# A mixer woven into a stream of expert rows: ScalarE's and VectorE's mixer steps placed four slots later, four-slot-earlier scores for the prompt

## The diff under test

TensorE's own mixer steps stay where they are. All steps of the sample's mixer on ScalarE and VectorE (`lru`), and all that follows on any engine (output projections, residuals, norms, turns, first queries), get a slot number larger by `LEAD = 4`. The border `LENT`, up to which the ring has 8 places, moves by four slots too. The scores of the prompt's units 33 to 39 of layer 0 are issued by TensorE four slots before the first slot of the unit ahead of them, instead of in it.

```diff
-LENT = SPAN - 64
+LENT = SPAN - 60
+LEAD = 4
...
# ScalarE
-                    sample_lru = lru(lambda n, what: SAMPLE + 9 + 16 * n + {"xp": (4, 6), "gt": (9, 12), "sig": (14, 16),
+                    sample_lru = lru(lambda n, what: SAMPLE + 9 + LEAD + 16 * n + {"xp": (4, 6), "gt": (9, 12), "sig": (14, 16),
                                                                           "ex": (17, 19), "sq": (20, 21)}[what[0]][what[1]], 0)
...
-                    yield SPAN - 41
+                    yield SPAN - 41 + LEAD
                     root_mean_square(5)
...
# VectorE
-                    yield from lru(lambda n, what: SAMPLE + 9 + 16 * n + {"conv": (6, 9), "mix": (18, 20), "scan": (22, 23),
+                    yield from lru(lambda n, what: SAMPLE + 9 + LEAD + 16 * n + {"conv": (6, 9), "mix": (18, 20), "scan": (22, 23),
                                                                          "y": (22, 24)}[what[0]][what[1]], 0)
-                    yield SPAN - 42
+                    yield SPAN - 42 + LEAD
                     residual(5, qp)
...
# TensorE
                     yield from lru(lambda n, what: SAMPLE + 9 + 16 * n + what // 3, 0)
                     for k in range(KD):
-                        yield SPAN - 48 + k // 2 + (1 if k >= 6 else 0)
+                        yield SPAN - 48 + LEAD + k // 2 + (1 if k >= 6 else 0)
...
-                        base = SPAN - 39 + 16 * b
+                        base = SPAN - 39 + LEAD + 16 * b
...
                     nxt = u + 1 if u + 1 < UNITS else None
-                    if nxt is not None and s == route_steps(u)[0] == 0:
+                    ahead = (g + LEAD) // TOPK + 1
+                    if (g + LEAD) % TOPK == 0 and HEADS * SB < ahead < HEADS * NB:
+                        scores(ahead)
+                    if nxt is not None and s == route_steps(u)[0] == 0 and not HEADS * SB < nxt < HEADS * NB:
                         scores(nxt)
```

More of the change, by code:

```diff
@@ L1681, in background @@
                     load_keys(HEADS + 1)
-                    sample_lru = lru(lambda n, what: SAMPLE + 9 + 16 * n + {"xp": (4, 6), "gt": (9, 12), "sig": (14, 16),
+                    sample_lru = lru(lambda n, what: SAMPLE + 9 + LEAD + 16 * n + {"xp": (4, 6), "gt": (9, 12), "sig": (14, 16),
                                                                           "ex": (17, 19), "sq": (20, 21)}[what[0]][what[1]], 0)
                     yield from with_prompt_keys(then_layer(sample_lru))
-                    yield SPAN + 7
+                    yield SPAN + 7 + LEAD
                     root_mean_square(8)
-                    yield SPAN + 10
+                    yield SPAN + 10 + LEAD
                     store_turned(8, qp)
@@ L1690, in background @@
                     rows_for(1, 1)
-                    yield SPAN + 13
+                    yield SPAN + 13 + LEAD
                     store_first(15, 3)
@@ L1750, in then_layer @@
                     yield from sample_lru
-                    yield SPAN - 41
+                    yield SPAN - 41 + LEAD
                     root_mean_square(5)
-                    yield SPAN - 38
+                    yield SPAN - 38 + LEAD
                     store_turned(5, acc[1])
-                    yield SPAN - 35
+                    yield SPAN - 35 + LEAD
                     store_first(12, 0)
-                    yield SPAN - 25
+                    yield SPAN - 25 + LEAD
                     root_mean_square(6)
-                    yield SPAN - 22
+                    yield SPAN - 22 + LEAD
                     store_turned(6, qp)
-                    yield SPAN - 19
+                    yield SPAN - 19 + LEAD
                     store_first(13, 1)
-                    yield SPAN - 9
+                    yield SPAN - 9 + LEAD
                     root_mean_square(7)
-                    yield SPAN - 6
+                    yield SPAN - 6 + LEAD
                     store_turned(7, qp)
-                    yield SPAN - 3
+                    yield SPAN - 3 + LEAD
                     store_first(14, 2)
@@ L2111, in background @@
                                               0.0, None, ALU.mult).then_inc(pads, 1)
-                    yield from lru(lambda n, what: SAMPLE + 9 + 16 * n + {"conv": (6, 9), "mix": (18, 20), "scan": (22, 23),
+                    yield from lru(lambda n, what: SAMPLE + 9 + LEAD + 16 * n + {"conv": (6, 9), "mix": (18, 20), "scan": (22, 23),
                                                                          "y": (22, 24)}[what[0]][what[1]], 0)
-                    yield SPAN - 42
+                    yield SPAN - 42 + LEAD
                     residual(5, qp)
-                    yield SPAN - 40
+                    yield SPAN - 40 + LEAD
                     norm(5)
-                    yield SPAN - 26
+                    yield SPAN - 26 + LEAD
                     residual(6, qp)
-                    yield SPAN - 24
+                    yield SPAN - 24 + LEAD
                     norm(6)
-                    yield SPAN - 10
+                    yield SPAN - 10 + LEAD
                     residual(7, qp)
-                    yield SPAN - 8
+                    yield SPAN - 8 + LEAD
                     norm(7)
-                    yield SPAN + 6
+                    yield SPAN + 6 + LEAD
                     residual(8, qp)
-                    yield SPAN + 8
+                    yield SPAN + 8 + LEAD
                     norm(8)
```

## The computation

```python
def _odd_mixer(h, w_in, w_out, cw, cb, w_a, b_a, w_x, b_x, lam, h0f, h0b):
    gate, xr = jnp.split(h @ w_in, 2, axis=-1)
    xc = _centred_dwconv(xr, cw, cb).astype(jnp.float32)
    hf, sf = _rglru(xc, w_a[0], b_a[0], w_x[0], b_x[0], lam[0], h0f)
    hb, sb = _rglru(jnp.flip(xc, axis=1), w_a[1], b_a[1], w_x[1], b_x[1], lam[1], h0b)
    y = (hf + jnp.flip(hb, axis=1)) * jax.nn.gelu(gate.astype(jnp.float32))
    return y.astype(h.dtype) @ w_out, sf, sb
# _rglru: r, i = sigmoid(x @ w_a + b_a), sigmoid(x @ w_x + b_x); a = exp(-8 softplus(-lam) r)
#         u = sqrt(1 - a*a) * (i * x);  h_t = a_t h_{t-1} + u_t
# _peer, per block of 128 tokens and head: scores against 2 x 128 keys, top 16 of each side, top 16 of
# the sums -> eidx, g;  act = gelu(u[eidx] . x);  out += sum_k (g * act)_k * v[eidx_k]
```

## Baseline

| | us |
|---|---|
| time, median of 3 (lowest, highest) | 4012.05 (4009.86, 4012.24) |
| the profiled execution, its own time | 4009.97 |
| its span in the profile | 4008.3 |
| PE busy | 2926.3 (73%) |
| DVE busy | 2960.5 (74%) |
| ACT busy | 1195.0 (30%) |
| POOL busy | 1512.8 (38%) |
| DMA | mean 372 GB/s over the span |

### One profiled run, no edit

The page is one execution under the profiler, slowest core; times in us unless marked ns, Lnnn a source line. Parts: engine busy times, 40 slices in busy tenths (PEclk is TensorE's granted clock), DMA queues, the critical chain, the costliest instruction groups (busy, mean ns, idle before and its releaser), DMA issues.

```text
span 4008.3 us, 46854 instructions
## 1 busy us (share of the span) xinstructions
PE 2926.3 (73%) x15434; PEld 1018.7 (25%) x15434; DVE 2960.5 (74%) x7554; ACT 1195.0 (30%) x2888; POOL 1512.8 (38%) x1313
## 2 busy tenths in 40 slices
PE   8999877766767767667997877676767767766665
PEld 5764522111211111112332321212122112321111
DVE  3433478888787878887676778787887878788776
ACT  3322322222122212134764231334242422123111
POOL 0000034444544454443223344444434434444442
PEclk9999988887978778778998887787778878777767
DMA  4138389999999999999879999999999999999997
GB/s 166 43 144 348 134 294 426 427 426 427 426 422 424 413 416 421 421 415 348 322 285 377 357 396 426 425 422 410 424 400 425 418 420 419 426 406 426 426 423 318
DMA packets 228515, 1492.26 MB, mean 372 GB/s; under 512 B 25644, under 2 KB 48988, under 8 KB 55608
## 3 DMA queue, kind: packets, MB, share of 16 engines
q0 software_dynamic: 184640, 1342.34, 81.3%
q1 hardware_dynamic: 36656, 135.89, 8.7%
q10 hardware_dynamic: 6984, 11.14, 0.8%
HBM read 1485.91 MB, written 3.37 MB: 372 GB/s over the span
## 4 chain that ended last, share of the span: by engine, by line
DMA 27%; DVE 23%; PE 22%; issue 11%; ACT 5%; POOL 1%; DVEq 1%; ACTq 0%; POOLq 0%
DMA early<-in_uv,trunk_index 14%; DMA trunk_ring<-in_uv,trunk_index 13%; PE trunk_acc L2273 11%; DVE trunk_ring L1918 3%; DVE trunk_diag L1927 3%; DVE early L1918 2%; PE trunk_qp L2230 2%; PE trunk_qp L2181 2%; PE trunk_qp L2310 1%; DVE trunk_onehot L1893 1%; DVE trunk_onehot L1889 1%; DVE trunk_pick L1896 1%; DVE trunk_work L1854 1%; PE trunk_acc L2310 1%; PE trunk_q L2223 1%
## 5 line engine op out<-in xcount | busy, mean ns | idle before, releaser
L2273 PE MATMUL trunk_acc<-trunk_ring,trunk_diag 64*64 64x512 f32 x5896 | 1016.7, 783 | 582.6 <-DVE trunk_diag L1927 561.6
L1398 POOL DMA_INDIRECT trunk_ring<-in_uv,trunk_index x737 | 865.6, 1174 | 1186.6 <-PE trunk_acc L2273 1056.6
L1918 DVE CUSTOM_DVE_ANT_0 trunk_ring<-trunk_ring,HY 128x1024 f32<-128x1024 f32 x737 | 899.3, 1222 | 277.7 <-DMA trunk_ring<-in_uv,trunk_index 264.0
L2273 PE MATMUL trunk_acc<-early,trunk_diag 64*64 64x512 f32 x4344 | 737.3, 769 | 435.6 <-DVE trunk_diag L1927 410.7
L1398 POOL DMA_INDIRECT early<-in_uv,trunk_index x543 | 635.0, 1169 | 871.0 <-PE trunk_acc L2273 816.8
L1486 ACT ACTIVATE trunk_acts<-trunk_dots 128x1 f32<-128x1 f32 x1280 | 256.0, 202 | 2285.6 <-DVE trunk_dots L1918 2284.4
L1918 DVE CUSTOM_DVE_ANT_0 early<-early,HY 128x1024 f32<-128x1024 f32 x543 | 662.2, 1221 | 205.5 <-DMA early<-in_uv,trunk_index 196.6
L2273 PEld LDWEIGHTS trunk_acc<-trunk_ring,trunk_diag 64*64 64x64 f32 x5896 | 199.0, 158 | 1286.4 <-DVE trunk_diag L1927 1126.2
L1927 DVE TENSOR_SCALAR trunk_diag<-trunk_halves,trunk_acts,trunk_gate 128x64 f32<-128x64 f32 x1200 | 372.3, 310 | 63.6 <-ACT trunk_acts L1486 63.3
L2273 PEld LDWEIGHTS trunk_acc<-early,trunk_diag 64*64 64x64 f32 x4344 | 142.9, 155 | 945.9 <-DVE trunk_diag L1927 819.8
L2230 PE MATMUL trunk_qp<-HT,trunk_wbuf 128*128 128x512 f32 x448 | 268.3, 682 | 0.0
(11 more groups left out here) (379 smaller groups left out, 3114.3 us busy)
## 6 DMA issues: line engine op xcount, KB each, us to landing
att_wm<-in_w_mod SPq DMA_DIRECT2D x20, 2048.0 KB, 11.2
trunk_wbuf<-in_w_q SPq DMA_DIRECT2D x24, 1024.0 KB, 9.0
trunk_wbuf<-in_w_lru SPq DMA_DIRECT2D x16, 1024.0 KB, 25.0
trunk_ring<-in_uv,trunk_index POOLq DMA_INDIRECT x737, 16.8
early<-in_uv,trunk_index POOLq DMA_INDIRECT x543, 16.4
trunk_wbuf<-in_w_rg SPq DMA_DIRECT2D x8, 1024.0 KB, 8.9
mod_wmod<-in_w_mod SPq DMA_DIRECT2D x6, 1024.0 KB, 11.9
wqvg<-in_w_hgrn_qvg SPq DMA_DIRECT2D x4, 1536.0 KB, 7.4
```

The costliest lines, as they stand in the source:

```text
L1398: pool.indirect_dma_start(row(slot), None, uv[:, :], bass.IndirectOffsetOnAxis(ap=index[:, u % 2, s:s + 1], axis=0), element_offset=unit_o ...
L1918: dve.tensor_tensor_reduce(u_rows, u_rows, HY[:, b, :], 1.0, 0.0, ALU.mult, ALU.add, dots[:, j:j + 1]).then_inc(dot_done, 1)
L2273: last = pe.matmul(acc[acc_of(u)][c * HALF:(c + 1) * HALF, r * 512:(r + 1) * 512], diag[rows, g % NDIAG, :], row(slot)[rows, D + c * 512:D ...
```

## Expected

TensorE was taken to bound the mixer, with DMA room to spare. Its 41.2 us of diagonal waits, less 10 for the last block and 3 for new waits, gave 28 us: 4012 - 28 = 3984 us, range 3962 to 4008.

## Timing with the edit

The edit hardly moved the run time (+0.20%).

The changed kernel takes 4018.48 us (median of 19 runs, 4014.35 to 4023.81), the kernel before 4010.93 us (median of 19, 4006.12 to 4014.51). The ratio is 1.0020, with a 95% interval of 1.0014 to 1.0026: slower by 0.2%, where 28 us or 0.7% less was forecast.

A forecast was written before the change was run, and what follows sets the result against it.

The forecast's parts named there:

- TensorE's program sets the pace in the mixer, and its dry spells are lost to the end: In the mixer TensorE is busy for all of 2000 to 2050 us, DMA share 0.85; TensorE's dry spells lengthen the kernel.
- VectorE blocked at its mix, ScalarE made no diagonals, TensorE ran dry; four slots more cover that: Per mixer block, VectorE waits 14.88 us for squares and TensorE idles 4.46; four slots, about 14 us, cover most of VectorE's wait.
- The early scores take away a wait of 12.3 us, which overlaps the same loss: In the mixer, issuing scores earlier removes a VectorE wait of 12.3 us, overlapping the loss already counted.
- 41.2 us of TensorE's waits for diagonals, less 10 for the last block, less 3 for new waits, gives 28: Over the mixer, TensorE's 41.2 us of diagonal waits minus 10 and 3 leaves a gain of 28 us.
- A few us of new waits: In the mixer, new small waits from the ring's 8 places take 3 us off the gain.
- The ring leaves little room beyond the new distance, some 3 us: In the mixer, the ring's 8 places leave VectorE little room beyond the new distance, costing 3 us in small waits.
- The last block has nothing to win, because VectorE bounds there: In the last mixer block TensorE has little but accumulation left, busy 33.15 of 50 us; about 10 us comes off the gain.
- The strongest way to the other side was the convolution, at about 10 us in each of four blocks and 4025 us: Convolution at VectorE's slot 13, needed by TensorE's gates at slot 10: stalls of about 10 us per block, time about 4025 us.
- the chance of 0.09: Whole kernel: the chance given to the change being slower by over 0.2% was 0.09.
- Its condition, rows that land too late: In the mixer, the convolution stalls arise if rows land too late for VectorE to be three to four slots ahead.

## Review

### Why the prediction was wrong

The main cause: the change removed the stall it was aimed at, and two other constraints that had had room before took its place. With the four slots, VectorE's convolution for the next block of the mixer came so late that TensorE waited for it (7.02, 4.93 and 4.40 us in blocks 1 to 3), and in the last block ScalarE and VectorE were asked to be 7 slots ahead of TensorE while the row ring had 6 places. With the second convolution moved two slots up, the changed kernel took 4005.4 us instead of 4018.5; with the ring kept at 8 places for 12 slots longer, 4006.2 us; with both, 3993.8 us, against 4010.9 for the kernel before. So the two cost 13.0 and 12.3 us, about 25 together, and the gain that they hid was 17 us: either alone took most of it, both made the kernel 7.5 us slower. With both edits but without the change the kernel took 4010.5 us, as before it.

Point by point:

- *TensorE's program sets the pace in the mixer, and its dry spells are lost to the end.* Right. When all obstacles were out of the way, the time fell by 0.45% on the kernel before, and in its trace 12.3 us of that stood at the end of the tail of the mixer.
- *VectorE blocked at its mix, ScalarE made no diagonals, TensorE ran dry; four slots more cover that.* Right. VectorE's wait for the squares fell from 51.8 to 16.5 us, and at slot 546 the changed kernel was 4.5 us ahead.
- *The early scores take away a wait of 12.3 us, which overlaps the same loss.* Right: 2.1 us of the wait were left, and alone the early scores gave 4011.0 us, a ratio of 0.9998. VectorE just blocked at its mix instead (54.5 us there, 51.8 before).
- *41.2 us of TensorE's waits for diagonals, less 10 for the last block, less 3 for new waits, gives 28.* This is the step that failed, and it failed in all three terms. The 3 us for new waits were about 25 (4018.5 less 3993.8). The 41.2 us were not all behind a mix: 12.7 of them come before the first one, in slots 516 to 521, while the first block's mix is at VectorE's slot 539. They stand, at 11.8 to 13.3 us, in the trace of every kernel that was run. And the last block had 15.2 of them, not 10. Waits of the kernel before, from 1840 to 1930 us and from 2100 to 2200 us, and of the kernel with both edits from 1840 to 1930:

```profile
PE trunk_acc L2273 <- ACT trunk_diag L1496: 12.7, 4, 4.8
...
PE trunk_acc L2273 <- ACT trunk_diag L1496: 15.2, 4, 8.5
...
PE trunk_acc L2277 <- ACT trunk_diag L1497: 11.8, 4, 3.9
```

What is left are three stalls of 4.46 us, 13.4 us of idle time, and the slow matmuls behind each. That is what the four slots could take away, and it is of the size of the 17 us that they gave in the end.

- *A few us of new waits* also left out that a mixer block is a loop over three engines: gate matmuls, sigmoids and squares, mix and scan, convolution, gate matmuls of the next block. In the kernel before there are 6.2 us of room between the end of block 1's convolution (1960.35 us) and its first gate matmul (1966.59). In the changed kernel the convolution ended 8.8 us later (1969.14), and TensorE, with its stall gone, was ready 4.4 us earlier (1962.21): 13.2 us against 6.2 of room, so a wait of 7.0. From the first gate matmul of block 1 to that of block 2 it is 64.6 us before (1966.59 to 2031.18) and 66.5 in the changed kernel (1969.24 to 2035.70), so a block got no shorter; with both edits it is 61.8 us (1959.92 to 2021.72).
- *The ring leaves little room beyond the new distance, some 3 us.* Right about the ring, wrong about where and how much. In blocks 0 to 2 the ring has 8 places, and TensorE's new waits there were for the convolution. VectorE's own waits for rows in blocks 0 to 2 did little harm: with both edits it still waited 55.7 us for rows from 1840 to 2150 us, at 3993.8 us for the kernel. The distance of 7 slots meets 6 places only in block 3: there TensorE, from slot 582 to 602, lost 10.3 us on the kernel before, and with 8 places kept it won 2.1 (with the convolution moved as well, it lost 10.8 with the short ring and won 1.1 with the long one). The change moved the ring's border by its own four slots, but that border was never where it was needed: block 3's gate matmuls run in slots 579 to 584.
- *The last block has nothing to win, because VectorE bounds there.* Right that nothing was won: with both edits, 11.2 us ahead at slot 582 became 12.3 at slot 602. But it also had something to lose, which wasn't counted. From 2100 to 2150 us VectorE was busy for 18.35 of 50 us, against 33.07 before: not bound by work, but idle, above all for lack of rows (it waited 29.2 us for them there, against 8.6 before).
- *The strongest way to the other side was the convolution, at about 10 us in each of four blocks and 4025 us.* TensorE did wait for the convolution, and that should have had more than the chance of 0.09. The size was 4.4 to 7.0 us in three blocks (the first block's convolution has no mix in front of it), 13.0 us of the kernel's time, which alone would have left some 5 us of the gain (4006.2 us with the ring kept long). Its condition, rows that land too late, is not what the trace shows: from the start of the mix to the end of the convolution VectorE waited for no row in blocks 1 to 3. Its steps there were late because they, and ScalarE's before them, had been moved.

A stall costs more than its idle time. After the 7.02 us, the next two groups of four gate matmuls took 3.75 and 3.17 us, and 1.88 some groups later, so 3.2 us more went. The granted clock was 0.90 from 1950 to 2000 us, against 1.00 in the 50 us before it: for a while TensorE ran at the lower of its two levels, 1.2 GHz instead of 2.4, where the same matmuls take twice as long. The Trainium skill, "TensorE: Matmul & The Clock Gate", in its Part 1 on the clock gate, says that the engine falls to half rate after idling and is back at the full rate only after it has been busy again for a while. The trace agrees, with 3.75 against 1.88 us.

What stays open: the run with the four slots in blocks 0 to 2 alone (4017.5 us) was to show the tail's loss by itself and doesn't, because it made a new stall of 8.58 us where the moved and the unmoved steps met: an unmoved step of ScalarE waited 16.95 us for a moved one of VectorE. The early scores were never taken out of the kernel that took 3993.8 us, so whether its gain needs them isn't known; alone they gave none. And in every kernel with the moved output projection some 5 us came back between slot 602 and the end (from 16.7 to 11.5 us behind in the changed one, 2.5 us of it by slot 620); the cause was not found.

### What to carry to other kernels

When steps of a software pipeline are moved to hide one wait, first count only the stalls that come after such a step (here 13.4 of 41.2 us, without those of the last block). Then follow the whole loop that the steps belong to, across engines, until it closes, and read how much room each of its other edges has. What the step is late by, plus what its consumer has gained, goes off that room (here 8.8 and 4.4 us off 6.2), and the rest comes back as a new wait. Last, hold the new distance between the engines against the depth of each buffer between them, at each place separately; a ring that shrinks for a while has to be judged by its short stretch. Edits that open such edges are worth nothing alone (4010.5 us, against 4010.2 beside it), but with the change the kernel took 3993.8 us, so a change that is neutral or slightly slower may be half of a good one.

### What of the hardware was not expected

The wait for the convolution stands in the profile as "issue", with no releaser. It was found by holding two timelines together: the convolution ended at 1969.14 us, the gate matmul started at 1969.24, and with the convolution moved up two slots the gate matmuls started at 1961.67 with no wait.

And a switch of ScalarE's function table cost little more than the load: in the changed kernel a diagonal ended at 1976.20 us and the sigmoid behind the load started at 1977.51.

```profile
1975.85 0.35 ACT L1497 ACTIVATE trunk_diag<-trunk_halves,trunk_prods 128x64 f32<-128x64 f32 x1
1976.22 1.28 ACT L1540 ACT_TABLE_LOAD   x1
1977.51 0.69 ACT L1540 ACTIVATE trunk_ring<-trunk_acc,trunk_chan 128x512 f32<-128x512 f32 x1
```

The Trainium skill, "ScalarE: Activation LUTs", section "What ACT_TABLE_LOAD costs", gives about 1283 ns for the load and about 1380 ns more for a drain, some 2.66 us in all for every switch. The load agrees (1283 ns). The drain isn't seen here, where the whole switch took 1.31 us, as it did at 209 of the 310 loads in the changed kernel's trace.
